# Turning normed rows with transposing DMAs from ScalarE's queue instead of TensorE transposes

## The diff under test

The plan's `nc` step no longer belongs to TensorE and VectorE, and takes no PSUM bank. ScalarE waits for the normed row, and for the last matmul that reads the operand's old contents, and issues eight transposing DMAs, each from 128x128 of `u` to 128x128 of `uT`. A semaphore for each of the two `u` buffers counts what has landed; matmuls that read `uT`, and the square that writes the `u` buffer next, wait for it.

```diff
     def plan_na(self, n):
...
-        n.old = self.norms[n.i - 2].tr if n.i >= 2 else None
+        n.old = self.norms[n.i - 2] if n.i >= 2 and self.norms[n.i - 2].uT is not None else None
     def plan_nc(self, n):
...
-        n.tr = self.pl.take()
-        n.ev = "act" if n.i % 2 else "dve"
+        n.tr = 128 * self.pl.nth(("ut", n.i % 2))
+        n.war = self.uT_read.get(id(n.uT))
         self.step("nc").n = n
...
+    def turned(self, e, n):
+        e.wait_ge(self.s_ut[n.i % 2], n.tr)
...
-    def pe_nc(self, e, s):
-        n = s.n
-        u, f = self.u[n.i % 2], n.tr
-        e.wait_ge(self.s_u, n.i + 1)
-        self.empty(e, f)
-        for k in range(8):
-            ins = e.transpose(out=self.psb(f)[:, k * 128:(k + 1) * 128], in_=u[:, k * 128:(k + 1) * 128], identity=self.identb)
-        ins.then_inc(self.full[f.i], 1)
     def pe_gu(self, e, s):
...
             for n in s.b.n1:
-                e.wait_ge(self.free[n.tr.i], n.tr.fr)
+                self.turned(e, n)
     def act_na(self, e, s):
...
         if n.old:
-            self.filled(e, n.old)
+            self.turned(e, n.old)
     def act_nc(self, e, s):
-        n, f = s.n, s.n.tr
-        if n.ev == "act":
-            e.wait_ge(self.full[f.i], f.k)
-            e.activation(out=n.uT[:, :, n.col:n.col + 128], in_=self.psb(f).rearrange("p (k t) -> p k t", k=8), func=AF.Copy).then_inc(self.free[f.i], 1)
+        n, u = s.n, self.u[s.n.i % 2]
+        e.wait_ge(self.s_u, n.i + 1)
+        if n.war:
+            self.filled(e, n.war)
+        for k in range(8):
+            e.dma_start_transpose(out=n.uT[:, k, n.col:n.col + 128], in_=u[:, k * 128:(k + 1) * 128]).then_inc(self.s_ut[n.i % 2], 16)
...
-    def dve_nc(self, e, s):
-        n, f = s.n, s.n.tr
-        if n.ev == "dve":
-            e.wait_ge(self.full[f.i], f.k)
-            e.tensor_copy(out=n.uT[:, :, n.col:n.col + 128], in_=self.psb(f).rearrange("p (k t) -> p k t", k=8)).then_inc(self.free[f.i], 1)
```

More of the change, by code:

```diff
@@ L305, in semaphores @@
         self.s_u = sem("normed")
+        self.s_ut = [sem("normed_transposed%d" % i) for i in range(2)]
         self.s_silu = sem("tail_tanh_made")
@@ L404, in plan_gu @@
         b.gu.append(s)
+        self.uT_read[id(self.uT1)] = s.last
         if s.jj == 1:
@@ L447, in plan_qj @@
         s.fill = self.pl.take()
+        self.uT_read[id(self.uTm)] = s.fill
         s.rp = len(self.ropes)
@@ L584, in plan @@
         self.sgs = None
+        self.uT_read = {}
         self.step("const")
@@ L913, in plan_ga @@
         s.last = s.tail or s.g
+        self.uT_read[id(b.uTg)] = s.last
         if j % 2:
@@ L950, in plan_mq @@
         s.last = s.tail or s.a
+        self.uT_read[id(self.uTm)] = s.last
         if j == 3:
@@ L1188, in pe @@
     def pe(self, e):
-        do = {"nc": self.pe_nc, "gu": self.pe_gu, "dn": self.pe_dn, "qj": self.pe_qj, "tq": self.pe_tq, "S": self.pe_S, "T": self.pe_T,
+        do = {"gu": self.pe_gu, "dn": self.pe_dn, "qj": self.pe_qj, "tq": self.pe_tq, "S": self.pe_S, "T": self.pe_T,
               "V": self.pe_V, "ga": self.pe_ga, "br": self.pe_br, "rows": self.pe_rows, "mq": self.pe_mq, "mk": self.pe_mk, "ot": self.pe_ot,
@@ L1545, in dve @@
     def dve(self, e):
-        do = {"nb": self.dve_nb, "nc": self.dve_nc, "gu": self.dve_gu, "dn": self.dve_dn, "qj": self.dve_qj, "tq": self.dve_tq, "S": self.dve_S,
+        do = {"nb": self.dve_nb, "gu": self.dve_gu, "dn": self.dve_dn, "qj": self.dve_qj, "tq": self.dve_tq, "S": self.dve_S,
               "T": self.dve_T, "V": self.dve_V, "mx": self.dve_mx, "ot": self.dve_ot, "br": self.dve_br, "rows": self.dve_rows, "mk": self.dve_mk,
```

## The computation

```python
def rmsnorm(x, g):
    xf = x.astype(jnp.float32)
    xf = xf * lax.rsqrt(jnp.mean(xf * xf, axis=-1, keepdims=True) + RMS_EPS)
    return (xf * g.astype(jnp.float32)).astype(x.dtype)

def decoder_layer(...):
    h = swiglu_half(x, *ffn1)                       # x + 1/2 * (silu(u @ w_gate) * (u @ w_up)) @ w_down, u = rmsnorm(x)
    z = rmsnorm(h, mix_norm) @ w_in                 # queries, keys, values and gates of both mixers
    ...                                             # sliding-window attention A, dilated attention B in 3 groups
    h = h + (sigmoid(g_a) * branch_a + sigmoid(g_b) * branch_b) @ w_out
    h = h + cross_attn(h, mem_k, mem_v, *cross)     # rmsnorm(h) @ w_q, 256 memory keys
    h = swiglu_half(h, *ffn2)
```

## Baseline

| | |
|---|---|
| time, median of 3 runs | 2900.96 us (2900.74 to 2907.54) |
| the profiled execution's time; span of its slowest core | 2905.5 us; 2904.0 us |
| spans of the eight cores | 2865.0 to 2904.0 us |
| TensorE matmuls busy | 2383.4 us, 82% |
| VectorE / ScalarE / GpSimd busy | 1193.6 / 891.0 / 400.5 us |
| L1218, gate and up matmuls (16 to each of 264 steps) | 979.6 us |
| chain that ended last, shares | TensorE 61%, DMA 14%, VectorE 7%, issue 7%, ScalarE 6% |
| DMA | 444.13 MB, mean 153 GB/s |

### Its profile

One profiled execution on the slowest core, in us unless ns is written; L12 is line 12 of the kernel. 1 busy time (PEld: TensorE's weight loads), 2 busy tenths in 40 slices (PEclk: granted clock), 3 DMA queues, 4 the chain that ended last, 5 costly groups with the idle time before them and its releaser, 6 DMA issues.

```text
span 2904.0 us, 45166 instructions; the slowest of 8 cores (2865.0 to 2904.0 us)
## 1 busy us (share of the span) xinstructions
PE 2383.4 (82%) x13976; PEld 1187.5 (41%) x13976; DVE 1193.6 (41%) x2394; ACT 891.0 (31%) x2186; POOL 400.5 (14%) x823
## 2 busy tenths in 40 slices
PE   4998896989989899888899464567886987897996
PEld 2454343444444444444454132333433443444453
DVE  2343242543544644543542124342425344444442
ACT  1121122342433533533543251321302131224210
POOL 1010111111101111132441111110001001000100
PEclk9999898999999999999999776788888999898998
DMA  9899977446455444276785725455584326143432
GB/s 176 146 182 210 244 180 205 149 121 197 146 150 168 143 144 162 94 176 148 150 177 166 185 70 122 121 150 159 145 206 148 137 98 215 62 180 100 165 133 87
DMA packets 102995, 444.13 MB, mean 153 GB/s; under 512 B 20624, under 2 KB 33552, under 8 KB 67696
## 3 DMA queue, kind: packets, MB, share of 16 engines
q1 hardware_dynamic: 64448, 303.44, 30.8%
q0 software_dynamic: 38320, 137.81, 25.6%
HBM read 456.14 MB, written 94.97 MB: 190 GB/s over the span
## 4 chain that ended last, share of the span: by engine, by line
PE 61%; DMA 14%; DVE 7%; issue 7%; ACT 6%; POOL 2%; SPq 1%; DVEq 0%; ACTq 0%; POOLq 0%
PE ps L1218 23%; PE ps L1238 15%; PE ps L1254 4%; PE ps L2286 4%; PE ps L2332 3%; DMA arena<-wscr 3%; DVE arena L1560 2%; DMA arena<-w_gu 2%; DMA wscr<-arena 2%; DMA o_kv<-arena 2%; ACT arena L1516 2%; DMA arena<-w_d 2%; PE ps L1353 1%; PE ps L1204 1%; PE ps L1335 1%
## 5 line engine op out<-in xcount | busy, mean ns | idle before, releaser
L1218 PE MATMUL ps<-arena 128*128 128x512 bf16 x4224 | 979.6, 390 | 19.9 <-DMA arena<-w_gu 11.1
L1218 PEld LDWEIGHTS ps<-arena 128*128 128x128 bf16 x4224 | 416.3, 100 | 511.0 <-issue 73.0
L1238 PE MATMUL ps<-arena 128*128 128x512 bf16 x2200 | 498.3, 386 | 10.2 <-DMA arena<-w_d 10.0
L1574 DVE SCALAR_TENSOR_TENSOR arena<-arena,ps 128x512 f32<-128x512 f32 x264 | 181.5, 687 | 565.2 <-ACT arena L1430 565.2
L1238 PEld LDWEIGHTS ps<-arena 128*128 128x128 bf16 x2200 | 216.0, 100 | 268.3 <-issue 29.9
L1430 ACT ACTIVATE arena<-ps 128x512 f32<-128x512 f32 x264 | 158.1, 599 | 462.5 <-PE ps L1218 462.4
L1560 DVE SCALAR_TENSOR_TENSOR arena<-arena 128x1024 bf16<-128x1024 f32 (+1 forms) x136 | 174.0, 1281 | 204.6 <-POOL arena L1746 204.2
L1516 ACT ACTIVATE arena<-ps,arena 128x256 bf16<-128x256 f32 x384 | 176.8, 473 | 264.1 <-DVE arena L1665 263.9
L1580 DVE TENSOR_TENSOR arena<-ps,arena 128x512 bf16<-128x512 f32 x264 | 182.3, 690 | 69.0 <-PE ps L1218 60.4
L1417 ACT ACTIVATE arena<-arena 128x1024 bf16<-128x1024 f32 x136 | 143.3, 1056 | 217.4 <-DVE arena L2510 59.2
L1204 PE MATMUL ps<-arena 128*128 128x128 bf16 x952 | 83.0, 238 | 154.2 <-DVE arena L1560 154.1
(11 more groups left out here) (206 smaller groups left out, 2288.1 us busy)
## 6 DMA issues: line engine op xcount, KB each, us to landing
arena<-wscr SPq DMA_DIRECT2D x171, 1024.0 KB, 5.9
wscr<-arena SPq DMA_DIRECT2D x42, 1024.0 KB, 10.9
arena<-w_gu POOLq DMA_DIRECT2D x33, 1024.0 KB, 10.9
arena<-wscr SPq DMA_DIRECT2D x18, 768.0 KB, 4.9
arena<-w_d POOLq DMA_DIRECT2D x12, 1024.0 KB, 12.1
arena<-xo SPq DMA_DIRECT2D x17, 512.0 KB, 12.4
hs<-arena POOLq DMA_DIRECT2D x17, 512.0 KB, 7.8
arena<-hs SPq DMA_DIRECT2D x17, 512.0 KB, 6.8
```

Source lines behind the costliest of these rows:

```text
L1218: ins = e.matmul(self.ps[f.i][:, 0:512], lhsT=wv[:, w, k, col], rhs=self.uT1[:, k, 0:512], start=(k == 0), stop=(k == 7))
L1238: ins = e.matmul(self.ps[f.i][:, :], lhsT=self.hT[:, s.f0 + k, x * 128:(x + 1) * 128], rhs=wv[:, k, :], start=(s.part == 0 and k == 0), st ...
L1574: e.scalar_tensor_tensor(out=t[:, 0:512], in0=t[:, 0:512], scalar=1.0, in1=self.ps[g.i][:, :], op0=ALU.add, op1=ALU.mult).then_inc(self.fr ...
```

## On the chip

New time over old: 1.3004, so slower.

The changed kernel takes 3783.63 us (median of 4 runs, 3762.55 to 3821.96) against 2904.01 us before: 1.3004 times the time, 95% interval 1.2939 to 1.307.

What follows compares the result with a forecast made beforehand. It took TensorE, 82% busy, as the bound, and around the norms a chain that TensorE waits for. Terms: 2901 + 320 - 100 = about 3120 us, range 2850 to 3550 us, with chance 0.75 for slower and 0.2 for faster.

Steps and rivals of the forecast that it cites:

- 320 us of losses: Whole kernel: 185 us in the last stage, 120 us in the first stage and 15 us at the start.
- 100 us won: On TensorE: 83.0 us of transposes and 154.2 us of idle before them go, idle returning in part; 100 us won in all.
- An issue was assumed at 1.1 us: ScalarE's queue: each transposing DMA's issue takes about 1.1 us, 8.8 us for a norm, 1050 us of queue.
- The first stage was put at 135 us: First stage: 120 us for 30 norms whose issues outlast TensorE's 7.4 us gate and up steps, and 15 us at the start.
- 4 us of overflow for 30 norms: First stage gate and up steps: 8.8 us of issue beside attention's ScalarE work exceeds 7.4 us of TensorE; 120 us.
- 15 us at the start: Start of the first stage: 15 us lost.
- The last stage was put at 185 us: Last stage: eight groups of four norms, each about 23 us longer from first normed to last turned row, give 185 us.
- A landing was put at 5.9 us: Every turn: a transposing DMA was given the 5.9 us that a reload takes to land.
- the rival by which an issue near 2 us would give over 3600 us: ScalarE's queue: an issue near 2 us gives over 3600 us; no chance of its own, slower in all 0.75.

## Review

### Why the prediction was right in direction and wrong in size

The main cause of the loss is the time for which issuing holds an in-order queue. Each of the 952 transposing DMAs held ScalarE's queue for a median of 1.265 us, and eight to a norm made each turn 10.1 us long. With one DMA for a norm, the same bytes and the same waits, the loss fell from 30.0% to 7.0% (3102 us against 3776 us). With four of twice the size, 5.1 us of issue for a norm, the kernel took 3283 us; with eight plain DMAs, which leave the rows unturned and issue in 4.9 us, 3241 us. At nearly the same time of issue, the number of DMAs and the turning itself made 42 us of difference.

The step of the prediction that failed is what the turns would cost TensorE: the sum had 320 us of losses less 100 us won, 220 us net, and the traces show 885 us net. What follows takes its terms one by one.

- **An issue was assumed at 1.1 us, since a transposing DMA has more pieces to describe than a plain one.** It took 1.265 us, and a plain one from the same queue 0.607 us. So 8.8 us for a norm became 10.1 us, and 1050 us in all 1276 us, some issues being held longer. The price was nearly right; from the measured rise between 5.1 and 10.1 us of issue, about 99 us for each us, an estimate of some 130 us of the 656 us miss is due to it. The reason given for it does not hold: 952 transposing DMAs made 152320 packets and 952 plain ones 137088, 160 against 144 each, and a single DMA of eight times the data was issued in the same 1.250 us.
- **The first stage was put at 135 us: 4 us of overflow for 30 norms beside the attention's work on ScalarE, and 15 us at the start. It lost 417 us; this term failed.** The start lost 45 us: the squares and the issues alternate in ScalarE's queue, and each of the first norms took 14.0 us. Another 139 us went before the first attention step, where the sum had nothing: 22 norms are turned by then, and up to there TensorE waited 143.3 us for turned rows (45.6 us for normed rows before the change) and 69.2 us for VectorE (10.5 us before). And 232 us went behind it, 5.3 us for each of 44 norms, because between the gate, up and down matmuls lie attention steps in which TensorE needs ScalarE's exp and copies within a few us: it waited 248.8 us for ScalarE there (44.7 us before). In one such place eight issues took 11.11 us, TensorE had 5.13 us of matmuls to cover them and stood 9.05 us. ScalarE was only 31% busy before, but an average says nothing of how soon the next copy is wanted. With the same DMAs issued from SyncE's queue the 232 us fell to 42 us, while of the 185 us ahead of the attention 124 us stayed.
- **The last stage was put at 185 us, eight groups of four norms at 23 us; all that follows the first stage lost 468 us. This term failed too.** Four norms ahead of the memory queries were to take 41 us from the first normed row to the last turned one; the queries began after 58.0 us, and TensorE stood 48.99 us. Of the 17 us, 9.5 are longer issues (32 took 44.7 us), 4.2 a gap while the squares of the third and fourth norm, held behind the first 16 issues for 21.32 us, went through the other engines, and the rest the first row's scaling and a landing of 7.7 us. The groups ahead of the memory queries and the gates made TensorE wait 295.3 us in all. The sum left out seven more waits, 154.0 us, ahead of gate and up matmuls and of the input projection, and 92 us more of waits for VectorE, whose cause stays open. With SyncE issuing, TensorE's waits for turned rows stayed at 574.8 us (592.6 us with ScalarE), but SyncE's queue had stores of its own to wait for, so no run shows what the length of the turn alone costs.
- **100 us were to be won on TensorE; nothing was.** The 83.0 us of transposes did go, but the busy time rose from 2383.4 to 2403.2 us, 103 us above the 2300 that were left, and the idle time rose by 865 us. The granted clock, 1.00 in the work ahead of the traced wait, was 0.50 (1.2 GHz) for the first 2.8 us of work after 49 us of idleness. Waits are paid twice there: once as they stand, once in the slower matmuls behind them.
- **A landing was put at 5.9 us, like a reload of weights.** The median was 2.4 us, but up to 33.8 us where turns met weight transfers, and 7.7 us at the traced place. With a single large DMA for a norm landings took up to 59.5 us turning and 29.0 us plain, and for the turning one they fill 12% of the chain that ended last.

The range, 2850 to 3550 us, and the rival by which an issue near 2 us would give over 3600 us let the loss grow too slowly with the issue, by some 67 us for each us of issue to a norm. From 1.25 to 5.1 us of issue the time rose by 47 us for each, from 5.1 to 10.1 us by about 99 us, and 3600 us was passed with an issue of 1.265 us. The direction was right for the reason given, ScalarE's queue filled with issues; the size was not.

The Trainium skill, DMA: Bandwidth & Descriptors, section Rules for kernel authors, advises to make many small transfers one large one and says that under 64 KB mostly overhead is paid. The runs agree: eight pieces of 32 KB, 1.265 us of queue each, became one of 256 KB at 1.250 us, and the kernel 674 us faster.

### What to carry to other kernels

Issuing a DMA is work of the queue that issues it (1.265 us each here), and shows neither as busy time nor on the engine's line of the page: look for it as "issue" in the idle time and as the sequencer's share of the chain. Before a small operation is turned into DMAs, multiply their number by one issue from the rows, and compare that with the distance to the next thing that another engine wants from this one, not with the engine's idle share; if the transfer can be described in one instruction, do that first. Another engine's queue is only better if nothing in it waits: SyncE's gave back 40% of the loss, and its own stores then held up the turns. A turn that ended close ahead of its matmuls on TensorE does not become free on a DMA: here even a single DMA for a norm was 7% slower than eight TensorE transposes and a copy.

### What was not expected of the hardware

- The median time of a transposing issue did not depend on its size: 1.265 us for 128x128, 1.278 us for 128x256 and 1.250 us for 128x1024, from ScalarE; 1.233 us for 128x128 from SyncE. A plain one took 0.607 and 0.602 us.
- The Trainium skill, Advanced Engine Details and Errata, section X-Bar Transpose (TRN2), says that transposing DMAs are as fast as regular ones. The median landing agrees, 4.0 us against 4.1 us for one DMA of 128x1024. The rest does not: twice the issue, twice the time of the DMA engines for the same bytes (some 307 us against 148 us), a longest landing of 59.5 us against 29.0 us, and 3102 us against 2966 us for the kernel with one DMA for a norm of either kind.
- An issue can be held up as well: one of the single transposing DMAs kept the queue for 9.805 us, and all 119 took 195.8 us where 119 medians are 149 us.
